# Turning the gathered rows of expert blocks 1 to 22 on VectorE instead of TensorE

## The diff under test

VectorE turns the gathered rows of blocks 1 to 22 itself, straight from `xg` in SBUF to `xgT`, in 16 squares (each of 32 rows by 32 columns for all 8 values of k, one instruction of 32 partitions by 256 elements). The 16 squares of block n+1 are dealt over the pieces of block n: 8 and 8 for two pieces, 5, 5 and 6 for three. In VectorE's order they stand behind the turning of the hidden rows of piece i and ahead of the scaling of the down products of piece i-1. The gate and up products of a piece in block n wait for all 16n squares. Block 0 is turned as before. The gather into a buffer of `xg` now waits for the squares read from it, and is issued at the first piece of block n-2 for block n, one block later than before.

```diff
@@ gpsimd
-                        if i in turn_at and turn_at[i] + 2 < NB:
-                            n = turn_at[i] + 2
-                            pool.wait_ge(f_tx, n - 1)
+                        if i in turn_at and 3 <= turn_at[i] + 1 < NB:
+                            n = turn_at[i] + 1
+                            pool.wait_ge(f_xd, 16 * (n - 2))
                             gather(n % 2, n, f_x[n % 2])
@@ tensor
-                    turn_rows(0)
+                    pe.wait_ge(f_x[0], 16)
+                    turn(xg[:, 0, :], 0, bank[1], bank[7]).then_inc(f_tx, 1)
                     for i in range(N):
                         s, at, m, first, last = PIECES[i]
                         n = block_of[i]
-                        pe.wait_ge(f_xe, 2 * (n + 1))
+                        if n == 0:
+                            pe.wait_ge(f_xe, 2)
+                        else:
+                            pe.wait_ge(f_xd, 16 * n)
...
-                        if i in turn_at:
-                            turn_rows(turn_at[i])
                         if i >= 1:
                             products(i - 1)
@@ vector
+                    def squares(i):
+
+                        n = block_of[i] + 1
+                        mine = [j for j in range(N) if block_of[j] == n - 1]
+                        at = mine.index(i)
+                        share = range(16 * at // len(mine), 16 * (at + 1) // len(mine))
+                        if at == 0:
+                            dve.wait_ge(f_x[n % 2], 16 * (n // 2 + 1))
+                            if n >= 2:
+                                dve.wait_ge(f_g, ends_of[n - 2] + 1)
+                        for o in share:
+                            r0, m0 = 32 * (o // 4), 32 * (o % 4)
+                            src = xg[r0:r0 + 32, n % 2, DC * m0:DC * (m0 + 32)].rearrange("p (m k) -> p k m", k=DC)
+                            v.transpose(xgT[m0:m0 + 32, n % 2, :, r0:r0 + 32], src).then_inc(f_xd, 1)
...
                         hidden_turned(i % 2, PIECES[i][2], f_t)
                         if i == 0:
                             row_lists()
-                        if i in turn_at:
-                            turned(turn_at[i])
+                        if block_of[i] + 1 < NB:
+                            squares(i)
                         if i >= 1:
                             evict(i - 1)
```

More of the change, by code:

```diff
@@ L1940, in step_kernel @@
             f_sel = sem(ctx, "f_sel")
+            f_xd = sem(ctx, "f_xd")
             f_idx = sem(ctx, "f_idx")
@@ L2082, in _ @@
                     with pool.If(n_extra > 0):
-                        pool.wait_ge(f_tx, NB)
+                        pool.wait_ge(f_xd, 16 * (NB - 1))
                         gather(0, NB, x_x[0])
@@ L2101, in _ @@
                     n_extra = count_extras(pe)
[L2103 to L2108, removed]
                     def products(i):
@@ L2257, in evict @@
                         multiply().then_inc(f_y, 1)
-                    turned(0)
+                    dve.wait_ge(f_tx, 1)
+                    rows_turned(0, f_xe)
                     for i in range(N):
```

## The program it belongs to

```python
order = jnp.argsort(eid)
tok_s = tok[order]
sizes = jnp.bincount(eid, length=N_EXPERTS).astype(jnp.int32)
xs = x[tok_s]
hid = jax.nn.silu(lax.ragged_dot(xs, w_gate, sizes)) * lax.ragged_dot(xs, w_up, sizes)
ys = lax.ragged_dot(hid, w_down, sizes) * wts[order][:, None].astype(x.dtype)
```

## Where the time went without the edit

| what | value |
|---|---|
| median of 3 runs | 1375.13 us (1373.76 to 1377.23) |
| the profiled execution's own time | 1374.53 us |
| its span | 1372.4 us |
| granted TensorE clock, mean of the span | 0.946 |
| TensorE matmul busy in the span | 1225.6 us (89%) |
| VectorE busy in the span | 737.7 us (54%) |
| mean DMA rate in the span | 222 GB/s |
| mean DMA rate from 800 to 1300 us | 387 GB/s |

### Profiler output for the unedited kernel

How to read it: one execution, slowest core, us unless ns; L and a number is a source line. 1 busy time by engine, 2 the same in 40 slices (tenths; PEclk the granted TensorE clock), 3 DMA queues, 4 the chain that set the end, 5 groups by cost and what they waited for, 6 DMA issues and landing times. The chain is left out here.

```text
span 1372.4 us, 20118 instructions
## 1 busy us (share of the span) xinstructions
PE 1225.6 (89%) x7349; PEld 583.8 (43%) x7349; DVE 737.7 (54%) x1712; ACT 302.8 (22%) x674; POOL 340.5 (25%) x523
## 2 busy tenths in 40 slices
PE   4889999999999998899963689989989999989966
PEld 1653444444456665445533433434333433343422
DVE  0243988889436561899898332423334343323418
ACT  0343444451157664010100000000000000000015
POOL 0213755556910000323220111111111111111113
PEclk9999999999989999999985699999999999999978
DMA  9901222222213105532116899797999999999875
GB/s 353 333 32 49 91 70 69 69 69 70 69 32 82 54 2 128 179 98 95 45 39 252 312 387 418 291 413 271 418 418 411 401 417 415 374 417 414 328 285 206
DMA packets 84577, 304.49 MB, mean 222 GB/s; under 512 B 18576, under 2 KB 31068, under 8 KB 63964
## 3 DMA queue, kind: packets, MB, share of 16 engines
q1 hardware_dynamic: 75068, 268.72, 50.7%
q10 hardware_dynamic: 2304, 16.78, 3.6%
q0 software_dynamic: 7104, 17.67, 3.5%
HBM read 286.10 MB, written 23.22 MB: 225 GB/s over the span
## 5 line engine op out<-in xcount | busy, mean ns | idle before, releaser
L1997 PE MATMUL psum<-wgu,xgT 128*32 128x256 f32 (+1 forms) x2592 | 334.1, 482 | 30.0 <-DMA wgu<-in_w_up_dram 28.6
L708 PE MATMUL psum<-w_sb,mixT 128*128 128x512 f32 x512 | 227.0, 596 | 0.0
L1997 PEld LDWEIGHTS psum<-wgu,xgT 128*32 128x32 f32 (+1 forms) x2592 | 126.8, 124 | 230.2 <-issue 174.2
L2265 DVE TENSOR_TENSOR hid<-silu,psum 128x256 f32<-128x256 f32 (+1 forms) x57 | 20.8, 364 | 297.7 <-ACT silu L2179 297.7
L2007 PE MATMUL psum<-wd,hidT 128*32 128x256 f32 (+1 forms) x1296 | 166.3, 469 | 0.0
L708 PEld LDWEIGHTS psum<-w_sb,mixT 128*128 128x128 f32 x512 | 94.9, 190 | 120.4 <-issue 107.7
L2063 POOL DMA_INDIRECT ys_dram<-yy,rowidx x57 | 56.5, 991 | 356.8 <-DVE yy L2233 348.4
L2179 ACT ACTIVATE silu<-psum 128x256 f32<-128x256 f32 (+1 forms) x57 | 19.3, 338 | 530.1 <-PE psum L1997 530.1
L1519 PE MATMUL psum<-w_o,mixT 128*128 128x512 f32 x256 | 116.7, 611 | 1.1 <-PEq L1193 1.1
L1010 DVE TENSOR_SCALAR_CACHE_REDUCE above<-bias,cand 128x384 int8<-128x384 f32 (+3 forms) x128 | 108.3, 846 | 4.6
L2007 PEld LDWEIGHTS psum<-wd,hidT 128*32 128x32 f32 (+1 forms) x1296 | 59.2, 121 | 89.7 <-issue 73.5
(11 more groups left out here) (399 smaller groups left out, 1513.2 us busy)
## 6 DMA issues: line engine op xcount, KB each, us to landing
wgu<-in_w_gate_dram SPq DMA_DIRECT2D x64, 1024.0 KB, 13.4
wgu<-in_w_up_dram SPq DMA_DIRECT2D x64, 1024.0 KB, 15.9
wd<-in_w_down_dram SPq DMA_DIRECT2D x64, 1024.0 KB, 13.1
ada_b<-in_w_ada_dram ACTq DMA_DIRECT2D x16, 1024.0 KB, 4.8
ada_a<-in_w_ada_dram SPq DMA_DIRECT2D x4, 2048.0 KB, 16.5
w_sb<-in_w_in_dram SPq DMA_DIRECT2D x4, 2048.0 KB, 9.9
y<-ys_dram SPq DMA_DIRECT2D x8, 1024.0 KB, 6.0
x_nat<-in_x_prompt_dram SPq DMA_DIRECT2D x8, 512.0 KB, 5.4
```

The lines of the kernel that those rows point to most:

```text
L708: last = nc.tensor.matmul(bank[2 + n % 2], mixT[:, k, t * P:(t + 1) * P], w_sb[:, k, n0:n0 + 512], start=(k == 0), stop=(k == DC - 1))
L1997: last = nc.tensor.matmul(out[m * j:m * j + m, 0:8 * m], xT[:, k, at:at + m], cols[:, j, :, :, :], start=(k == 0), stop=(k == DC - 1))
```

## On the chip

Change in run time: +6.0%.

The changed kernel takes 1456.3 us (1455.23 to 1460.74, 4 runs), the kernel before 1374.45 us beside it: ratio 1.0599, interval 1.0571 to 1.0628. It is about 82 us slower, far above the range.

A forecast was written before the change was run, and what follows sets the result against it. TensorE was taken to set the expert stage's pace, with transfers nearly saturated. Blocks with two 64-row pieces added 26 us, the others -7 and +3, together +22; less 4 us for late weights, it predicted 1393 us, range 1372 to 1416.

The forecast's parts named there:

- Slower, through a wait behind the last piece: Next gate and up products wait for squares behind the last piece's hidden rows: 4.0 us at 64 rows; slower 0.76.
- 0.47 us a square: VectorE's time per turning square, estimated from 0.33 us for 128 elements plus 0.134 us for doubling the elements.
- VectorE's load fits in its idle time: VectorE's added load in the expert stage, some 7.5 us more a block, was said to fit in its idle time.
- 35 us saved: TensorE's turning between two products, loads and a gap, goes away: 1.6 us a block, 35 us for 22 blocks.
- I take off 4 us: Part of the new waits for squares falls where weights were late anyway, so 4 us came off the loss.
- The later gather: The gather of rows into xg, issued later by the change, was said to have a block's time to land.

## Afterwards

### Why the prediction was right in its direction and wrong in its size

The main cause of the slowdown is where the last squares of a block stand. VectorE turned the last share of the next block's rows only behind the hidden rows of the present block's last piece, and the next gate and up products need all 16 squares. TensorE stood idle 98.6 us for them in 22 waits, and behind 21 of those waits its first products ran at a lowered clock (0.50 to 0.76 at first), which made the gate and up products 28.8 us longer than before. When the same 352 squares were dealt so that a block's last piece had none, the wait fell to 11.6 us and the kernel took 1378.8 us against 1376.1 us before, where the changed one takes 1456.3 us.

The forecast was +18 us, the measured loss +82 us. Two steps of the sum failed most: the price of a square, and the clock, which was put at nothing.

| term | forecast | from the traces |
|---|---|---|
| wait for squares | +58 us | +98.6 us |
| gate and up products slower | 0 | +28.8 us |
| turning that TensorE is rid of | -35 us | -25.4 us |
| waits for weights that fall away | -4 us | -23.2 us |
| down products | 0 | -0.6 us |
| sum | +18 us, rounded | +78.2 us |

- **Slower, through a wait behind the last piece: right.** The forecast had 4.0 us of waiting behind a last piece of 64 rows, and behind one of 32 rows 0.6 or 2.4 us, by the piece ahead of it. When the squares were made to cost what the forecast had assumed (read in a row, below), these waits measured 3.9, 1.3 and 2.2 us, 60 us in all where the forecast's add up to 58. The path and the overlap were right, but for a backlog of some 0.7 us (third point).
- **"0.47 us a square": the mis-sized term.** It came from doubling the elements of operations that read neighbouring floats. The squares read every eighth float (a stride of 32 bytes) and took 0.63 us, 0.66 from start to start (5.24 us for 8). Reading the same floats in a row they took 0.435 us, 0.46 from start to start: the size was right, the stride was left out. With squares in a row the wait fell by 38 us and the kernel to 1418.5 us. The Trainium skill's page "SBUF — State Buffer", section "Door 1: The DMA port swizzle", says that SBUF has lines of 16 bytes and that each access crossing into a new line costs extra; the 435 against 631 ns agrees, but with only these two orders run the lines are not shown to be the reason.
- **"VectorE's load fits in its idle time": wrong where the last piece has 32 rows.** On average it fits; in that place it doesn't. In the case looked at, VectorE was still at the squares and the scaling of the 64-row piece ahead when the last piece's silu came, and multiplied 2.05 us late. The prediction had 0.6 us of waiting for such a block; it measured 3.46 us in five of the seven. Most of that is the price of a square once more: with squares in a row 1.3 us was left.
- **TensorE's clock: left out, without a reason.** The sum took products to last what they last in the kernel before. Behind an idle of 5.45 us the granted clock was 0.50 (1.2 GHz) and the first products of the block took 8.46 us instead of 7.03. With needless products of TensorE filling most of each wait the mean granted clock from 800 to 1300 us was 0.99 instead of 0.90, gate and up products fell from 363.0 to 327.5 us and the kernel from 1456.3 to 1428.4 us, with the squares no earlier. The page "TensorE: Matmul & The Clock Gate" of the Trainium skill, Part 1, says that the array is throttled unless activity releases it; the two levels here agree.
- **"35 us saved" by removing TensorE's turns: too much, and too much as a gain.** The prediction counted part of a gap of 0.81 us as TensorE's time. That gap lies between weight loads (PEld); TensorE's products (PE) follow one another without a gap there, and the same 0.81 us stands at 1060.97 us, where nothing is turned:

```profile
1046.00 1.16 PE L1988 MATMUL psum<-const,xg 128*128 128x128 f32 x8
...
1047.09 3.65 PE L2007 MATMUL psum<-wd,hidT 128*64 128x512 f32 x16
...
1060.97 2.96 PEld L1997 LDWEIGHTS psum<-wgu,xgT 128*32 128x32 f32 x60 [0.81 <-issue]
```

TensorE got 25.4 us of busy time back. With the turns gone and next to no squares the kernel took 1370.6 us, only 2 to 9 us less than before: 10.1 us went into its wait for weights (28.6 to 38.7), 3.8 us into slower gate and up products and 3.1 us into the one wait for squares that was left. The transfers ran at 387 GB/s before and at 394 then. That they set the limit is argued from this; in no run were they changed.

- **"I take off 4 us" for waits that coincide with late weights: too little.** In the slower kernel the weights came early enough, and the wait for them fell from 28.6 to 5.4 us. This is the reverse of the point above: where TensorE and the transfers are near balance, time taken from or given to TensorE is partly handed to the weights. Without it the miss would have been larger still.
- **The later gather: right.** No wait on gathered rows appears beyond the first block's.

What stays open: why the clock did not fall in one of the 22 waits, and where 3.7 us went in the kernel whose last pieces take no squares; it is rid of the turning but no faster than the kernel before, because 11.6 us of waiting for squares are left and the waits for weights are 7.4 us longer.

### What to carry to other kernels

When work moves from one engine to another, look for the last consumer's wait, not the new engine's average load: what the next block needs must not stand behind the present block's last link, and the same work dealt one piece earlier cost next to nothing (1378.8 us against 1376.1 before the change). Charge every new idle stretch of TensorE with the slower products that may follow it (here up to 2.9 us each), and price a moved operation by its own access pattern. And before counting a removal as a gain, look whether the time was TensorE's own and not a gap in its weight loads, and ask how much of it a nearly saturated transfer will take back.

### What the runs showed of the hardware that was not expected

A VectorE turn of 32 x 256 floats takes 435 ns read in a row and 631 ns read with a stride of 32 bytes, 45% more. A kernel got 28 us faster from 352 needless matmul instructions (79.5 us busy) in stretches where TensorE would have waited, because its products behind them then kept the full clock. The clock did not fall after every wait of one length: of two waits of 3.46 us in the changed kernel, one was followed by 64-row products of 9.91 us (at 1218 us, granted clock 0.50 at first) and one by products of 7.09 us (at 1328 us, granted clock 1.00).
